# A hybrid layer with sixteen experts: all experts in the unrolled part, a loop for further visits only, the last sum scaled ahead of it, and the opening transfers in another order

## The chip, the cores and the metric

The kernel runs on one core of a Trainium2 chip. The metric is the device time of one execution in microseconds, the median over several runs. A profile of one execution, taken by the hardware profiler, goes with it.

## The reference, cut to what matters

One transformer layer is computed for a prompt of 128 tokens and a sample of 256 tokens (model width 1024), all in float32. The part around the change is the opening and the mixture of experts at the end:

```python
def context_layer(x, c_ctx, lw):            # the sample's layer has the same form, with its own c
    sh1, sc1, g1, sh2, sc2, g2 = modulation(c_ctx[None, :], lw['w_mod'], lw['b_mod'])  # silu(c) @ w_mod + b_mod
    h = rms_norm(x, lw['norm1_g']) * (1.0 + sc1) + sh1
    mix, h_final, ckv, k_rope = token_mixer(h, ...)   # h @ w_in, then a gated recurrence and attention
    x = x + g1 * mix
    h = rms_norm(x, lw['norm2_g']) * (1.0 + sc2) + sh2
    x = x + g2 * hier_moe(h, lw)

def hier_moe(h, lw):   # a group of four experts by argmax, in it the best two, weights `combine` [tokens, 16]
    for e in range(16):
        he = silu(xt @ exp_w1[e]) * (xt @ exp_w3[e])        # 1024 -> 512
        out = out + combine[:, e:e + 1] * (he @ exp_w2[e])  # 512 -> 1024
```

## The kernel before

The program is written engine by engine, each with its own list of instructions and hand-set semaphores. The stages follow one another: the modulation and the first norm; the products with `w_in`; the recurrence; attention; the output products; the second norm and routing; the experts. SP issues nearly all weight transfers, in the order of `stream_plan`, into a ring of four slots of 2 MB; a chunk whose slot was used before waits until the last product that read it is done. `psum_plan` fixes the order in which TensorE fills the eight PSUM banks and names the engine that empties each.

**The opening.** SP issues chunk `mod` 0, waits for the constants and for the eleven transfers of small vectors (`vec_in`), and then issues `mod` 1, the tokens `x`, `mod` 2, `mod` 3 and the four chunks of `w_in` (`xrnn` 0, `xrnn` 1, `qlat`, `kvlat`). ScalarE issues the constants, the vectors and two cache transfers at its start. POOL issues, after its memsets, eight transfers of the recurrence's block weights, six vectors spread to all partitions and two of the router's weights, through its own queue. When `mod` 3 is there, its product is copied, turned (`modT`) and made into `scale1`; TensorE has meanwhile turned the normed tokens (`hT`, eight blocks of 128 features). VectorE empties the eight blocks with scale and shift, two instructions each, and the first product with `w_in` (`xrnn` 0, line 1351) waits for all eight. VectorE runs the 28 small instructions of `softplus_cols` before it comes to `modT`.

**The experts.** A visit (`unit`) handles up to 64 tokens of one expert. Its tokens are gathered by a product with a 0/1 map (`gather`), the up products with `w1` and `w3` follow (lines 1495 and 1496, eight blocks of rows, weights loaded in halves), then the map is turned (line 1504), `hid` = silu times the other product is turned (line 1522), and the down product with `w2` follows (line 1532). ScalarE and VectorE weight its result into `ye`; `scatter` (line 1482) spreads it over the 384 tokens in six products of 128x512, in the next visit, and VectorE adds the six pieces to `acc` (`add_scattered`). Visits alternate between two sets of weights. The first `STATIC` = 15 visits are unrolled; while one runs, the tokens of a later one are gathered, a quarter per visit. The rest is a loop on all engines over a count read from memory: expert 15 first, then one visit for each full 64 tokens by which an expert overflows. Every looped visit uses weight set 1 and gathers the tokens of the next by `gather_more` (line 1473, 48 groups of products) between its map and its hidden part. The copy of a map into `SWT` waits, in the last unrolled visit and in the loop, for all scatters of the visit before:

```python
act.wait_ge(sc_done, 6 * k if more or k == STATIC - 1 else 6 * max(k - 1, 0))
```

After the last visit come six scatters, six adds, and for each of the three token tiles a multiplication by the gate (`bc`) and an addition to `x2`, both of 128x1024 on VectorE, then one store of 512 KB per tile.

Of the kernel before, what the change touches and what calls it, by code (L numbers as in the profile page):

```python
# [5 lines left out]
ALU = mybir.AluOpType  # L6
# [23 lines left out]
STATIC = NE - 1  # L30
MORE = 12
# [31 lines left out]
def psum_plan():  # L63
# [5 lines left out]
    g += [("hT", f, "dve") for f in range(KT)]  # L69
# [63 lines left out]
def hybrid_step(nc, io, y_prompt, y_sample, new_ckv, new_krope, new_state):  # L133
# [10 lines left out]
    with ExitStack() as ctx:  # L144
# [128 lines left out]
        nrf, pcur = small(1), small(NT)  # L273
        nri = mem[:, at[0]:at[0] + 1].bitcast(I32)
        small(1)
        expert_no = mem[:, at[0]:at[0] + MORE + 1].bitcast(I32)
        small(MORE + 1)
# [61 lines left out]
        def map_of(k):  # L339

            return 1 if k == STATIC - 1 else k % 2

        w1, w3, w2 = ([view(w_at[b][j], *dims) for b in range(2)] for j, dims in enumerate(((KT, HID), (KT, HID), (HB, D))))
        h2_hi = rounded("h2_hi", at_y, NT, D)
# [87 lines left out]
        def out_of(kind, which):  # L432
# [14 lines left out]
        cols_ready, tanhc_ready, silu_ready, hT_ready = (sem(n) for n in (  # L447
            "cols_ready", "tanhc_ready", "silu_ready", "hT_ready"))
# [9 lines left out]
        final = sem("final")  # L458
# [3 lines left out]
        h2hi_ready = sem("h2hi_ready")  # L462
        S_ready, gathered, xe_ready, sil_ready, hid_ready = (sem(n) for n in (
            "S_ready", "gathered", "xe_ready", "sil_ready", "hid_ready"))
        map_turned, swt_ready, slot_ready = sem("map_turned"), sem("swt_ready"), sem("slot_weight_ready")
        h_turned, heT_ready, yhi_ready, ye_ready = (sem(n) for n in ("hidden_turned", "heT_ready", "yhi_ready", "ye_ready"))
        pos_cur, twice_ready = sem("pos_cur"), sem("twice_ready")
# [6 lines left out]
        def _(sp):  # L474
# [4 lines left out]
            for n, (kind, c) in enumerate(chunks):  # L479
# [63 lines left out]
            units = sp.value_load(nri[0:1, :], min_val=1, max_val=MORE)  # L543
            with sp.Fori(0, units) as i:
                e = sp.value_load(expert_no[0:1, bass.ds(i, 1)], min_val=0, max_val=NE - 1)
                unit_loads(1, STATIC // 2 + i, e)


        @block.gpsimd
        def _(pool):  # L550
# [6 lines left out]
            pool.wait_ge(zeroed, 6)  # L557
            lv = lruw.rearrange("p (j k) m -> p j k m", k=4)
# [36 lines left out]
            pool.memset(acc, 0.0).then_inc(acc_step, 1)  # L595


        @block.scalar
        def _(act):
# [18 lines left out]

            rows(va_row, BMOD, io["b_mod"][0])
            rows(va_row, N1, io["norm1_g"][0])  # L620
            rows(va_row, N2, io["norm2_g"][0])
            rows(va_row, CVEC, io["c_ctx"])
            rows(va_row, CVEC + KT, io["c"][0])
# [6 lines left out]
            act.dma_start(ckv[:, 3, 0:KVL], io["cache_mla_ckv"][0, 0]).then_inc(cache_in, 16)  # L630
            act.dma_start(ckv[:, 3, KVL:CK], io["cache_mla_krope"][0, 0]).then_inc(cache_in, 16)

# [10 lines left out]
            act.activation(rs[:, 0:NT], ss[:, 0:NT], ACT.Sqrt, scale=1.0 / D, bias=eps).then_inc(root, 1)  # L643

            for n, (kind, which, who) in enumerate(plan):
# [17 lines left out]
                if kind == "mod":  # L663
                    if which >= 2:
                        act.wait_ge(filled, done("modT", which - 2))
                    act.activation(mrow[which % 2], b[:, :], ACT.Copy).then_inc(freed["act"], 1)
                if kind == "xrnn":
# [130 lines left out]
            def unit(k, b, n, more):  # L798
# [4 lines left out]
                act.wait_ge(sc_done, 6 * k if more or k == STATIC - 1 else 6 * max(k - 1, 0))  # L803
                act.activation(SWT[1 if more else map_of(k)], banks[1][:, 0:NTOK + 2], ACT.Copy).then_inc(swt_ready, 1)
                act.wait_ge(h_turned, k + 1)
                act.activation(heT, banks[0][:, 0:HB * T].rearrange("p (f t) -> p f t", t=T), ACT.Copy).then_inc(heT_ready, 1)  # L806
                if more:
                    act.wait_ge(gathered, k + 2)
                    act.activation(xe[1][:, :, T * (QUAD - 1):T * QUAD], banks[2].rearrange("p (f s) -> p f s", s=T), ACT.Copy).then_inc(xe_ready, 1)
                elif k < NE - QUAD:  # L810
# [13 lines left out]
            for k in range(STATIC):  # L824
                unit(k, k % 2, k // 2, False)
# [766 lines left out]
```

## Time and profile before

| what | value |
|---|---|
| median of 3 runs | 806.9 us (806.24 to 807.08) |
| the profiled execution, its own time | 806.84 us |
| its span, first to last instruction | 805.0 us |
| mean granted TensorE clock | 0.938 of full speed |
| busy share of the span: PE, VectorE, ScalarE, POOL | 89%, 49%, 32%, 13% |

The span is what the profiler's times run over; 1.84 us of the execution lie outside it. Busy shares are averages over stages with different limits, so a change is read from its own stage. A line number in a row can be that of a helper.

### The profile page before, as it was taken

To read this page: it belongs to the slowest core of one execution; us is meant where nothing else is said; L and a number is where in the kernel's file an instruction comes from. 1 tells how busy PE (TensorE), PEld (TensorE's weight loads), DVE (VectorE), ACT (ScalarE), POOL (GpSimd) and SP (SyncE) were. 2 spreads that over 40 slices of the span, in tenths; PEclk is the share of its full clock that TensorE was granted. 3 is DMA by queue.
4 is the path that set the end of the run, shared out by engine and by line. 5 is a ranking of instruction groups with operands and counts; after the bars stand their busy time and mean duration, and the time that the engine had idled before them with its cause. 6 is when DMAs were issued, how large, how long until landed. Compare 5 with 4: busy or idle time off the path is not lost.

```text
span 805.0 us, 8977 instructions
## 1 busy us (share of the span) xinstructions
PE 718.0 (89%) x3292; PEld 431.0 (54%) x3292; DVE 397.0 (49%) x814; ACT 257.8 (32%) x479; POOL 102.8 (13%) x67
## 2 busy tenths in 40 slices
PE   2479999999899969999997995999999999998992
PEld 0145565555565625878996774545445445333661
DVE  0344413777765556545217656255634435434226
ACT  0301117777455533334333333222222212211100
POOL 7000000000000084403545510000000000000000
PEclk9889999999999985999999997999999999999676
DMA  9982237583400410030446119599999999999501
GB/s 266 373 303 95 94 133 260 203 297 114 178 0 1 163 46 1 1 105 1 151 157 247 49 48 394 225 393 397 392 393 394 397 393 392 394 396 388 200 25 78
DMA packets 76728, 171.81 MB, mean 213 GB/s; under 512 B 2984, under 2 KB 5648, under 8 KB 76688
## 3 DMA queue, kind: packets, MB, share of 16 engines
q1 hardware_dynamic: 74496, 167.52, 56.3%
q0 software_dynamic: 688, 1.57, 1.0%
q10 hardware_dynamic: 1504, 2.18, 0.7%
q8 instruction: 26, 0.43, 0.2%
q14 instruction: 14, 0.11, 0.0%
HBM read 169.53 MB, written 1.73 MB: 213 GB/s over the span
## 4 chain that ended last, share of the span: by engine, by line
PE 38%; DVE 5%; DMA 5%; SPq 3%; issue 2%; ACT 1%; POOL 1%; DVEq 0%; ACTq 0%
PE bank L1495 12%; PE bank L1532 7%; PE bank L1464 3%; DVE mem L848 3%; PE bank L1297 2%; PE bank L1482 2%; PE bank L1298 2%; PE bank L1299 2%; PE bank L1473 2%; DMA mem<-in_exp_w 2%; SPq L516 2%; DMA mem<-in_w_out 1%; POOL ring_r L592 1%; DMA mem<-in_w_in 1%; PE bank L1504 1%
## 5 line engine op out<-in xcount | busy, mean ns | idle before, releaser
L1351 PE MATMUL bank<-mem 128*128 128x384 f32 x384 | 132.3, 502 | 7.7 <-DVE mem L853 4.8
L848 DVE TENSOR_TENSOR mem<-mem,bank 128x512 f32<-128x512 f32 (+1 forms) x119 | 74.4, 682 | 106.6 <-ACT mem L801 90.1
L848 DVE TENSOR_TENSOR mem<-mem 128x386 f32<-128x386 f32 (+13 forms) x183 | 99.8, 551 | 47.2 <-ACT mem L694 18.6
L1495 PE MATMUL bank<-mem 128*64 128x512 f32 x272 | 120.0, 593 | 2.3 <-DMA mem<-in_exp_w 1.5
L1496 PE MATMUL bank<-mem 128*64 128x512 f32 x272 | 120.0, 593 | 0.0
L1351 PEld LDWEIGHTS bank<-mem 128*128 128x128 f32 x384 | 73.7, 196 | 64.1 <-ACT mem L689 5.9
L1495 PEld LDWEIGHTS bank<-mem 128*64 128x64 f32 x272 | 37.0, 137 | 80.2 <-issue 75.1
L592 POOL TENSOR_TENSOR ring_r<-mem,ring_r 128x1024 fp32r<-128x1024 f32 x28 | 68.6, 2473 | 84.4 <-ACT ring_r L660 84.1
L1532 PE MATMUL bank<-mem 128*64 128x512 f32 x272 | 68.0, 646 | 3.3 <-ACT mem L806 3.3
L856 DVE SCALAR_TENSOR_TENSOR ye<-bank,mem,ye 64x512 fp32r<-64x512 f32 x34 | 25.5, 749 | 51.0 <-ACT ye L819 50.3
L819 ACT ACTIVATE ye<-bank,mem 64x512 fp32r<-64x512 f32 x34 | 23.2, 682 | 69.4 <-PE bank L1532 69.0
L1532 PEld LDWEIGHTS bank<-mem 128*64 128x64 f32 x272 | 19.5, 148 | 43.0 <-issue 37.8
L801 ACT ACTIVATE mem<-bank 64x512 f32<-64x512 f32 x17 | 10.0, 588 | 96.1 <-PE bank L1496 96.1
L1482 PE MATMUL bank<-ye,SWT 128*128 128x512 f32 x102 | 35.8, 455 | 5.3 <-DVE ye L856 2.4
L590 POOL CAST y_hi<-mem 128x768 fp32r<-128x768 f32 x4 | 4.1, 1036 | 268.6 <-DVE mem L848 268.6
L1496 PEld LDWEIGHTS bank<-mem 128*64 128x64 f32 x272 | 37.0, 137 | 0.0
L1319 PE MATMUL bank<-mem 128*32 128x512 f32 x192 | 28.2, 714 | 9.6 <-DMA mem<-in_w_mod 6.9
L856 DVE SCALAR_TENSOR_TENSOR mem<-mem 128x386 f32<-128x386 f32 (+3 forms) x63 | 33.7, 540 | 3.3 <-ACT mem L635 1.4
L660 ACT ACTIVATE ring_r<-mem 128x1024 fp32r<-128x1024 f32 x24 | 24.6, 1053 | 29.6 <-DMA mem<-in_w_in 17.7
L852 DVE TENSOR_SCALAR mem<-mem 128x1 f32<-128x1 f32 (+2 forms) x69 | 31.4, 457 | 2.3
L856 DVE SCALAR_TENSOR_TENSOR mem<-mem,bank 128x384 f32<-128x384 f32 x16 | 8.8, 551 | 38.3 <-PE bank L1299 38.3
L1357 PE MATMUL bank<-mem 128*128 128x384 f32 (+1 forms) x96 | 27.3, 446 | 0.0
(221 smaller groups left out, 1145.1 us busy)
## 6 DMA issues: line engine op xcount, KB each, us to landing
mem<-in_exp_w SPq DMA_DIRECT2D x102, 1024.0 KB, 14.1
mem<-in_w_mod SPq DMA_DIRECT2D x12, 2048.0 KB, 8.5
mem<-in_w_in SPq DMA_DIRECT2D x8, 2048.0 KB, 8.4
mem<-in_w_o_rnn SPq DMA_DIRECT2D x2, 2048.0 KB, 10.9
mem<-in_w_out SPq DMA_DIRECT2D x2, 2048.0 KB, 10.0
mem<-in_x_sample SPq DMA_DIRECT2D x2, 1024.0 KB, 11.3
mem<-in_w_o_mla SPq DMA_DIRECT2D x1, 2048.0 KB, 7.5
mem<-in_w_in SPq DMA_DIRECT2D x1, 1536.0 KB, 16.1
```

The costliest lines, as they stand in the source:

```text
L592: pool.tensor_tensor(lo, whole, hi.bitcast(F32), ALU.subtract).then_inc(lo_made["pool"], 1)
L660: act.activation(hi, whole, ACT.Copy).then_inc(hi_made["act"], 1)
L848: return dve.tensor_tensor(out, a, b, op, **kw)
L852: return dve.tensor_scalar(out, a, s1, None, op0)
L856: return dve.scalar_tensor_tensor(out=out, in0=a, scalar=s, in1=b, op0=op0, op1=op1)
L1319: mm = pe.matmul(b[g:g + 32, :], silu_c[:, f, :], w[:, f, :], start=(f < 4), stop=(f >= 4))
L1351: mm = pe.matmul(b[:, 0:NTOK], w[:, f, P * (which % 4):P * (which % 4) + P], hT[:, f, :], start=(f == 0), stop=(f == KT - 1))
L1357: mm = pe.matmul(b[:, 0:width], hT[:, f, which * P:which * P + P], w[:, f, :], start=(f == 0), stop=(f == KT - 1))
L1482: pe.matmul(banks[4 + m % 4][:, :], SWT[b][:, t * P:t * P + P], ye[:, 512 * hf:512 * hf + 512], start=True, stop=True)\
L1495: pe.matmul(banks[0][0:T, :], xk[:, f, :], w1[b][:, f, :], start=(f == 0), stop=(f == KT - 1))
L1496: mm = pe.matmul(banks[0][T:2 * T, :], xk[:, f, :], w3[b][:, f, :], start=(f == 0), stop=(f == KT - 1))
L1532: mm = pe.matmul(banks[1][T * hf:T * hf + T, :], heT[:, f, :], w2[b][:, f, 512 * hf:512 * hf + 512], start=(f == 0), stop=(f == HB - 1))
```

## The change

Opening: SP no longer waits before `mod` 1. POOL waits for `mod` 3 to land before it issues its sixteen transfers. ScalarE issues the two conditions' vectors first and the cache transfers only after the first norm's root. The eight `hT` blocks are emptied by VectorE and ScalarE in turn, the first `w_in` product waits block by block, and `softplus_cols` runs just ahead of the first convolution.

Experts: sixteen visits are unrolled, the loop holds further visits only and runs at least once; it uses weight set 0, which is given back by visit 14. A looped visit gathers its own tokens at its start, ahead of the scatters of the visit before. In visit 15 and in the loop the scatters of the visit before stand ahead of and between the two halves of the up products ("early").

End: while the looped visit runs, POOL (tiles 0 and 1) and VectorE (tile 2) write `total` = `acc` times gate plus `x2`. After the last visit each scattered piece is multiplied by the gate on VectorE and added to `total`: upper half rows on VectorE, lower half rows on POOL. Stores go by half rows of 256 KB.

```diff
-STATIC = NE - 1
-MORE = 12
+STATIC = NE
+MORE = 13
...
-    g += [("hT", f, "dve") for f in range(KT)]
+    g += [("hT", f, "act" if f % 2 else "dve") for f in range(KT)]
...
-                if n == 1:
-                    sp.wait_ge(const_in, 16)
-                    sp.wait_ge(vec_in, 16 * 11)
...
-                unit_loads(1, STATIC // 2 + i, e)
+                unit_loads(0, STATIC // 2 + i, e)
...
             pool.wait_ge(zeroed, 6)
+            pool.wait_ge(loaded[slot_of(("mod", 3))], 16 * loads(chunk_no[("mod", 3)]))
...
+            with pool.Fori(0, units) as i:
+                pool.wait_ge(acc_step, 6 * (STATIC + i) + 1)
+                for t in range(2):
+                    pool.tensor_tensor(total[:, t, :], acc[:, t, :], bc[:, t, :], ALU.mult).then_inc(out_scaled, 1)
+                    pool.wait_ge(out_scaled, 2 * i + t + 1)
+                    pool.tensor_tensor(total[:, t, :], total[:, t, :], x2[:, t, :], ALU.add).then_inc(before_last, 1)
+            pool.wait_ge(before_last, 2 * units + 1)
+            for t in range(NT):
+                pool.wait_ge(scaled, 2 * t + 1)
...
+                pool.tensor_tensor(total[:, t, 0:512], total[:, t, 0:512], acc[:, t, 0:512], ALU.add).then_inc(final_low, 1)
...
+                if kind == "hT" and who == "act":
...
+                        act.activation(hT[:, f, lo:hi], b[:, lo:hi], ACT.Identity, scale=scale1[:, f, c:c + 1], bias=mcol[:, SH1 + f, c:c + 1])\
...
-                act.wait_ge(final, t + 1)
...
-                act.dma_start(dst, x2[:, t, :]).then_inc(stored, 16)
+                for hf, ready in ((1, final_high), (0, final_low)):
+                    act.wait_ge(ready, t + 1)
+                    act.dma_start(dst[:, 512 * hf:512 * hf + 512], total[:, t, 512 * hf:512 * hf + 512]).then_inc(stored, 16)
...
-                        softplus_cols()
...
+                    if j == 0:
+                        softplus_cols()
...
-                    chain(ts(nrf, order[:, OVER * NE - 1:OVER * NE], 1.0, ALU.add))
+                    chain(ts(nrf, order[:, OVER * NE - 1:OVER * NE], 1.0, ALU.max))
...
+                if i is not None or k == STATIC - 1:
+                    add_scattered(k - 1)
+                if i is not None:
+                    dve.wait_ge(acc_step, 6 * k + 1)
+                    tt(total[:, 2, :], acc[:, 2, :], bc[:, 1, :], ALU.mult).then_inc(out_dve, 1)
+                    dve.wait_ge(out_dve, 2 * i + 1)
+                    tt(total[:, 2, :], total[:, 2, :], x2[:, 2, :], ALU.add).then_inc(out_dve, 1)
                 dve.wait_ge(sil_ready, k + 1)
                 tt(hid, hid, banks[0][T:2 * T, :], ALU.mult).then_inc(hid_ready, 1)
...
+            for m in range(6):
+                t, hf = m // 2, m % 2
+                seg = slice(512 * hf, 512 * hf + 512)
+                dve.wait_ge(sc_done, 6 * (STATIC + units - 1) + m + 1)
+                tt(acc[:, t, seg], banks[4 + m % 4][:, :], bc[:, min(t, 1), seg], ALU.mult).then_inc(scaled, 1)
+                if hf == 1:
+                    dve.wait_ge(scaled, m + 1)
+                    tt(total[:, t, seg], total[:, t, seg], acc[:, t, seg], ALU.add).then_inc(final_high, 1)
...
-                    if kind == "xrnn" and which == 0:
-                        pe.wait_ge(hT_ready, KT)
-                        pe.wait_ge(*out_of("hT", KT - 1))
...
+                        if kind == "xrnn" and which == 0:
+                            pe.wait_ge(hT_ready["act" if f % 2 else "dve"], f // 2 + 1)
+                            pe.wait_ge(*out_of("hT", f))
...
+                early = i is not None or k == STATIC - 1
...
+                if i is not None:
+                    pe.wait_ge(twice_ready, k + 1)
+                    gather_more()
+                if early:
+                    pe.wait_ge(ye_ready, 2 * k)
+                    scatter(k - 1, before, 0, 4)
...
                     if f % 4 == 3:
                         mm.then_inc(w_used[b], 1)
+                    if f == 3 and early:
+                        scatter(k - 1, before, 4, 6)
```

## Rows read from the trace of the kernel before

**Rows 1.** The page: the costliest group of up products, over the whole run
```profile
L1495 PE MATMUL bank<-mem 128*64 128x512 f32 x272 | 120.0, 593 | 2.3 <-DMA mem<-in_exp_w 1.5
```

**Rows 2.** The timeline, opening: start, us, engine, line, count, [idle before <- releaser]
```profile
0.72 10.27 SPq L508 DMA_DIRECT2D mem<-in_w_mod  x2
...
35.78 0.17 DVE L852 TENSOR_SCALAR mem<-mem 128x16 f32<-128x16 f32 x1
...
39.32 0.16 PEld L1319 LDWEIGHTS bank<-mem 128*32 128x32 f32 x8 [0.17 <-DMA mem<-in_w_mod]
...
42.52 2.78 PE L1333 MATMUL bank<-mem 128*128 128x128 f32 x24
...
43.55 6.26 DVE L853 TENSOR_SCALAR mem<-bank,mem 128x128 f32<-128x128 f32 x16
...
50.06 25.16 PE L1351 MATMUL bank<-mem 128*128 128x384 f32 x68 [4.76 <-DVE mem L853]
...
58.48 0.28 ACT L671 ACTIVATE mem<-bank 128x128 f32<-128x128 f32 x1 [16.57 <-PE bank L1351]
...
59.14 0.48 DVE L853 TENSOR_SCALAR mem<-mem 128x386 f32<-128x386 f32 x1 [9.33 <-ACT mem L672]
...
63.64 0.28 ACT L671 ACTIVATE mem<-bank 128x128 f32<-128x128 f32 x1 [4.61 <-PE bank L1351]
```

**Rows 3.** DMA queues, first 30 us: POOL's packets, MB, share of 16 engines
```profile
q0 software_dynamic: 688, 1.57, 26.0%
```

**Rows 4.** DMA issued at 0.7 us: KB, us to landing
```profile
mem<-in_w_mod SPq DMA_DIRECT2D x1, 2048.0 KB, 9.0
```

**Rows 5.** DMA issued between 10 and 11.2 us: the second chunk
```profile
mem<-in_w_mod SPq DMA_DIRECT2D x1, 2048.0 KB, 13.9
```

**Rows 6.** Busy time by stretch: us, PE, PEld, DVE, ACT, POOL, clock, DMA share, GB/s
```profile
639.40:654.00 14.60, 14.60 (x78) 6.76 (x77) 6.43 (x12) 3.25 (x7) 0.00 (x0) 1.00 1.04 393
```

**Rows 7.** The same view, 2 us within the first looped gather
```profile
746.00:748.00 2.00, 2.00 (x11) 2.00 (x11) 0.33 (x1) 0.00 (x0) 0.00 (x0) 0.50 1.05 385
```

**Rows 8.** Timeline of TensorE, visits 13 to 16 and the last scatters
```profile
711.86 3.65 PE L1532 MATMUL bank<-mem 128*64 128x512 f32 x16
...
728.70 5.24 PE L1532 MATMUL bank<-mem 128*64 128x512 f32 x16 [0.92 <-ACT mem L806]
...
737.57 0.64 PE L1495 MATMUL bank<-mem 128*64 128x512 f32 x1 [0.20 <-DMA mem<-in_exp_w]
...
755.50 5.49 PE L1532 MATMUL bank<-mem 128*64 128x512 f32 x16 [0.94 <-ACT mem L806]
...
781.50 6.14 PE L1532 MATMUL bank<-mem 128*64 128x512 f32 x16 [0.94 <-ACT mem L806]
790.08 2.96 PE L1482 MATMUL bank<-ye,SWT 128*128 128x512 f32 x6 [2.44 <-DVE ye L856]
```

**Rows 9.** The chain that ended last: a pair of up products, a looped gather
```profile
740.79 0.42 PE bank L1495
...
743.88 8.93 PE bank L1473 x48
```

**Rows 10.** Timeline of ScalarE: the map's copy in visit 14
```profile
727.88 0.49 ACT L804 ACTIVATE SWT<-bank 128x386 fp32r<-128x386 f32 x1 [3.35 <-PE bank L1482]
```

**Rows 11.** Timeline of VectorE from the last weighting of `ye` on
```profile
788.41 1.53 DVE L856 SCALAR_TENSOR_TENSOR ye<-bank,mem,ye 64x512 fp32r<-64x512 f32 x2 [6.88 <-ACT ye L819]
790.91 3.67 DVE L848 TENSOR_TENSOR mem<-mem,bank 128x512 f32<-128x512 f32 x6 [0.97 <-PE bank L1482]
794.62 7.27 DVE L848 TENSOR_TENSOR mem<-mem 128x1024 f32<-128x1024 f32 x6
```

**Rows 12.** Timeline of POOL around 450 us
```profile
443.95 10.39 POOL L592 TENSOR_TENSOR ring_r<-mem,ring_r 128x1024 fp32r<-128x1024 f32 x4 [3.52 <-ACT ring_r L660]
```

**Rows 13.** Timeline of VectorE in the same stretch
```profile
446.36 8.52 DVE L848 TENSOR_TENSOR mem<-mem 128x512 f32<-128x512 f32 x3
...
455.52 0.69 DVE L848 TENSOR_TENSOR mem<-mem 128x512 f32<-128x512 f32 x1
```

More of the change, by code:

```diff
@@ L339, in map_of @@
         def map_of(k):
-            return 1 if k == STATIC - 1 else k % 2
+            return 0 if k == STATIC - 1 else k % 2
         w1, w3, w2 = ([view(w_at[b][j], *dims) for b in range(2)] for j, dims in enumerate(((KT, HID), (KT, HID), (HB, D))))
+        total = view(ring_at[1], NT, D)
         h2_hi = rounded("h2_hi", at_y, NT, D)
@@ L457, in hybrid_step @@
             "scale2_ready", "h2T_low_ready", "h2T_high_ready", "sel_ready", "exact_ready", "route_exp"))
-        final = sem("final")
+        before_last, scaled, final_low, final_high = (sem(n) for n in (
+            "sum_before_last", "last_scaled", "final_low_half", "final_high_half"))
         stored = sem("stored")
@@ L796, in _, with unit @@
             act.wait_ge(stored, 16 * 3)
-            def unit(k, b, n, more):
+            def unit(k, b, n, i):
+                if i is not None:
+                    for h in range(2):
+                        act.wait_ge(gathered, NE + 2 * i + h + 1)
+                        act.activation(xe[0][:, 4 * h:4 * h + 4, 0:T], banks[2 + h][:, 0:4 * T].rearrange("p (f s) -> p f s", s=T), ACT.Copy)\
+                           .then_inc(xe_ready, 1)
                 act.wait_ge(w_used[b], 4 * n + 2)
@@ L1031, in _ @@
                         ins = stt(out[:, :, 1], mcol[:, row:row + KT, 1], 1.0, va[:, nrm:nrm + KT], ALU.add, ALU.mult)
+                        ins.then_inc(scale1_ready if which == 3 else scale2_ready, 1)
                         if which == 3:
-                            chain(ins)
-                        else:
-                            ins.then_inc(scale2_ready, 1)
-                elif kind == "hT":
+                            dve.wait_ge(scale1_ready, 1)
+                elif kind == "hT" and who == "dve":
                     f = which
@@ L1468, in gather_more @@
             def gather_more():
[L1470 to L1475 removed]
+                for h in range(2):
+                    for f in range(4 * h, 4 * h + 4):
+                        for part in (h2_hi, h2_lo):
+                            for t in range(NT):
+                                mm = pe.matmul(banks[2 + h][:, T * (f % 4):T * (f % 4) + T], part[:, t, f * P:f * P + P], twice[:, t, 0:T],
+                                               start=(part is h2_hi and t == 0), stop=(part is h2_lo and t == NT - 1))
+                    mm.then_inc(gathered, 1)
             def scatter(k, b, first, end):
@@ L1498, in unit @@
                         mm.then_inc(w_used[b], 1)
-                if before is not None:
+                    if f == 3 and early:
+                        scatter(k - 1, before, 4, 6)
+                if before is not None and not early:
                     pe.wait_ge(ye_ready, 2 * k)
@@ L1508, in unit @@
                 mm.then_inc(map_turned, 1)
-                if before is not None:
+                if before is not None and not early:
                     scatter(k - 1, before, 0, 4)
-                if i is not None:
-                    pe.wait_ge(twice_ready, k + 2)
-                    gather_more()
-                elif k < NE - QUAD:
+                if i is None and k < NE - QUAD:
                     if u == 0:
@@ L1523, in unit @@
                 mm.then_inc(h_turned, 1)
-                if before is not None:
+                if before is not None and not early:
                     scatter(k - 1, before, 4, 6)
```

116 lines of the change are left out of this document (63 added, 53 removed).

## The prediction

> **What bounds the kernel now.** I read the page first, then the opening and the end as timelines, the stretches of both in the view of busy time by stretch, the DMA view, and last the chain that ended last. The reader should see four things.
>
> First, there are 17 visits, not 16: the up products stand with 272 instructions, 16 a visit [rows 1]. Fifteen are unrolled, so the loop runs twice, for expert 15 and for one overflow. After the change sixteen are unrolled and the loop runs once: the work stays 17 visits, and what goes is one looped gather's place on the path.
>
> Second, in the opening TensorE waits on DMA. SP's second issue ends at 10.99 us [rows 2], held by the wait for the small vectors, and `mod` 3 lands at 39.3 us, when its weight load starts after a DMA wait [rows 2]. The first `w_in` product starts at 50.06, after 4.76 us without work, when VectorE has emptied the last `hT` block [rows 2].
>
> Third, an unrolled visit takes 14.6 us with TensorE busy throughout and the DMA engines full at 393 GB/s [rows 6]. The stage is bound by TensorE with DMA just behind: in visit 15 the second half of the weights is waited for 0.20 us [rows 8].
>
> Fourth, the loop and the end are chains. Visit 15 lasts from 733.94 (728.70 + 5.24) to 760.99, 27.05 us, visit 16 from there to 787.64, 26.65 us [rows 8], with TensorE at half clock (0.50, that is 1.2 of 2.4 GHz) in the gather [rows 7]. From 787.64 to the span's end at 805.0, 17.36 us, almost all is VectorE: weighting, six adds, six full-row operations of 1.21 us (7.27 / 6) [rows 11].
>
> All sums are against the profiled execution's 806.84 us; the median, 806.9, is 0.06 above it.
>
> **Opening.** Up to `mod` 3 SP moves four chunks of 2048 KB and 1536 KB of `x`: 9.96 MB, 25.3 us at 393 GB/s [rows 6]. The first chunk landed 9.0 us after its issue [rows 4], 3.6 more than its 5.3 us of transfer; I take these 3.6 us for starting and for sharing with the small vectors. So `mod` 3 lands at 0.7 + 25.3 + 3.6 = 29.6 in place of 39.3. The steps from landing to the start of the `hT` products stay 3.2 us (39.32 to 42.52), these last 2.78 [rows 2]: TensorE is ready for `w_in` at 35.6. The emptying hides: VectorE takes 0.78 us a block (6.26 / 8), ScalarE's copy of 128 columns takes 0.28 [rows 2], two engines share the blocks, and the product follows block by block.
>
> The weights of `xrnn` 0 come next on SP's queue: 29.6 + 5.3 = 34.9 if nothing interferes. But POOL's sixteen transfers now start at 29.6 too. They took 26.0% of the 16 engines' first 30 us [rows 3], 7.8 us, and when they ran beside the second chunk it needed 13.9 us to land [rows 5]. All of them ahead of `xrnn` 0 gives 42.7, none 34.9, where TensorE's 35.6 decides. I take the middle, 38.8, as POOL's packets start some time after these weights and then compete. **Opening: 50.06 − 38.8 = −11.3 us.** Bounds −7.4 and −14.5; and the first output block took 8.42 us to its emptying (50.06 to 58.48) where the next came 5.16 us later [rows 2], so if TensorE, having waited less, keeps its clock, up to 3.3 more: −17.8.
>
> At nothing: `softplus_cols`, 28 instructions of 0.17 us with short waits, some 5.3 us, starting at 35.78, moves into VectorE's 9.33 idle us before the first convolution [rows 2] (price 5.3 without that cover). POOL's transfers are read after eight output blocks of 5.16 us, the moved cache transfers later still. The shift carries on, since DMA is full again only in the expert stage, whose start moves with it.
>
> **Visit 14.** Its map copy no longer waits for all scatters of visit 13; ScalarE stood 3.35 us before it [rows 10], TensorE's down product 0.92 [rows 8]. I take −0.9. The product itself took 5.24 us after that gap, against 3.65 in visit 13 [rows 8]; I take the 1.6. **−2.5 us**, bounds 0 and −2.5.
>
> **Visit 15.** Unrolled, it is a visit of 14.6 us [rows 6] without a gather quarter but with silu, `hid` and the copies uncovered, which I set equal. New is the wait at its start: the scatters stand first, and `ye` is ready 2.3 us after the down product (787.64 to 789.94), the scatter at 2.44 [rows 8, 11]. Queued behind are all its up products. The pause may cost clock; the opening's 3.3 us is the most that a pause cost, I take 2.5. 14.6 + 2.4 + 2.5 = 19.5 against 27.05: **−7.5 us**; bounds −10.0 (no clock lost) and −5.1 (3.3 and a down product of 5.24). DMA does not bind: visit 14 ends at 731.4, the second half is wanted after 2.4, four scatters (1.0: the last six took 2.96 at half clock [rows 8]), eight pairs of 0.42 [rows 9] and two scatters (0.5), at 738.7, and landed at 737.57 [rows 8]. Visit 16's weights follow on the full queue (set 0 is free since visit 14): 5.3 us for the rest of visit 15's, first half 5.3 later, at 748, wanted at about 760.
>
> **Visit 16.** The same parts as before (gather 8.93 [rows 9], up products, down product of 6.14 at half clock [rows 8]), in another order: 26.65 us. The `hid` multiplication (512 columns, as the 0.69 of [rows 13]) and the silu before it, taken as long, used to be covered by the map and scatters ahead of the gather; now they stand open: +1.4. And VectorE has two operations on `total` tile 2 in front of the `hid` multiplication, while POOL works on tiles 0 and 1. What that does the trace shows at 446 us: three VectorE operations with both inputs in SBUF took 8.52 us, 2.84 each, while POOL ran four of its own at 2.60 [rows 12, 13]; the same operation took 0.69 once POOL was done [rows 13]. Each waits out a running POOL operation. If VectorE starts first, `hid` is reached after 1.21 + 2.60 + 1.21 = 5.0 us in place of 2.4; 2.6 us of this the second half of up products would hide either way. So +2.4, and +5.0 if POOL starts first. I take VectorE first. **+3.8 us**; bounds −2 (no waiting, less half clock in the gather) and +8.
>
> The Trainium skill says the same from the other side ("SBUF — State Buffer", section "Who interferes with whom"): a VectorE instruction with two SBUF inputs and a GpSimd instruction that reads SBUF exclude each other for a whole instruction, and whichever issues first makes the other wait. The rows at 446 us agree; by the rule with POOL first the sum below would be 2.6 us longer.
>
> POOL's four operations take 4 × 2.60 + 2.4 = 12.8 us from the last add, `ye` of visit 16 is ready about 15 us after it: hidden, with 2.4 to spare.
>
> **End.** Six multiplications read PSUM (0.61 each, 3.67 / 6 [rows 11]), three additions of half rows (half of 1.21) and POOL's three (half of 2.60) share `total`'s tiles. With the exclusion each tile takes 0.6 + 1.4 + 0.6 = 2.6 us: 7.9 in all. 2.44 to the scatter, 0.83 to the first result (790.08 to 790.91), 7.9, 0.5 for a second store's issue and the 3.1 us that lay behind VectorE's last (801.89 to 805.0): 14.8 against 17.36. **−2.5 us**; without the exclusion 5.7 for 7.9, −4.8.
>
> Sum: −11.3 − 2.5 − 7.5 + 3.8 − 2.5 = −20.0. **806.84 − 20.0 = 786.8 us.**
>
> **Rivals.**
> - *Opening early, no exclusion.* `xrnn` 0 at 35.6 with the clock kept (−6.5) and VectorE and POOL out of each other's way (−4.7): 776, with parts of it 772 to 780. For it: little of POOL's traffic is issued yet when these weights move. Against: rows 13. Chance 0.2.
> - *POOL in the way twice.* Its transfers all ahead of `xrnn` 0 (+3.9), POOL first in visit 16 (+2.6), clock lost in visit 15 (+2.4): 795, 794 to 799. For it: rows 5. Against: the queues would have to favour POOL throughout. Chance 0.17.
> - *Slower: POOL's sums become the end.* The place is the last stage's wait for `before_last`. Past the 2.4 us to spare, each us more per POOL operation costs four there and 1.5 in the end, 5.5; the gain of 20 is gone at about 2.6 + 4.1 = 6.7 us an operation. The only rows are at 2.60 with VectorE in contention, so 0.03.
> - *The loop is empty and still runs once*: not here, since 17 visits were counted.
>
> The forecast, 780 to 794, gets 0.58; 0.02 is left for no change. For 8 in 10 I reach half into both neighbours: 776 to 797. Faster by over 0.2% (what a measurement can tell here): 0.95, within 0.2%: 0.02, slower: 0.03.
>
> **What would show it.** The second `mod` issue right behind the first; the first `w_in` product near 39, waiting for DMA and not for VectorE; one gather of 48 groups; visit 15 some 19.5 us, the last visit about 30; VectorE's additions to `total` at two to three times their own length beside POOL; 14.8 us from the last down product to the end. The prediction fails if the weights of `xrnn` 0 land elsewhere than 35 to 43, if the pauses in visits 15 and 16 cost more clock than the opening's, or if POOL runs late.

## The result and the profile after

The changed kernel takes 775.5 us (median of four runs, 773.79 to 776.21) against 806.6 us (804.34 to 807.08): a ratio of 0.9617, 95% interval 0.9598 to 0.9636. The forecast was 786.8 us, with a range of 776 to 797: the sign is right, the time lies 0.5 us below the range, and the gain of 31.1 us is half as large again as the 20.0 predicted. The profiled execution of after took 773.79 us, its span is 771.7. In the rows PE stands for TensorE's products, PEld for its weight loads, DVE for VectorE, ACT for ScalarE; SPq and ACTq are the transfers that SP and ScalarE issue.

There are still 17 visits, as the up products on the page show (answers to [rows 1]):

```profile
L1553 PE MATMUL bank<-mem 128*64 128x512 f32 x272 | 122.6, 603 | 2.2 <-DMA mem<-in_exp_w 1.4
```

The opening, as a timeline of all engines (answers to [rows 2]):

```profile
6.43 8.37 SPq L510 DMA_DIRECT2D mem<-in_w_mod  x2
...
30.05 0.16 PEld L1359 LDWEIGHTS bank<-mem 128*32 128x32 f32 x8 [0.47 <-DMA mem<-in_w_mod]
...
30.66 1.54 POOL L566 DMA_DIRECT2D mem<-in_lru_wa  x2 [25.28 <-DMA mem<-in_w_mod]
...
33.25 2.78 PE L1373 MATMUL bank<-mem 128*128 128x128 f32 x24
...
34.28 3.18 DVE L880 TENSOR_SCALAR mem<-bank,mem 128x128 f32<-128x128 f32 x8
34.34 3.32 ACT L689 ACTIVATE mem<-bank,mem 128x128 f32<-128x128 f32 x8 [1.70 <-DVE mem L883]
...
35.87 9.52 PE L1391 MATMUL bank<-mem 128*128 128x384 f32 x29
...
41.23 0.28 ACT L695 ACTIVATE mem<-bank 128x128 f32<-128x128 f32 x1 [3.57 <-PE bank L1391]
```

The weight load of `mod` 3 waits for DMA until 30.05 (39.32 before). The first `w_in` product has no idle time in front of it: it starts at 35.87 (50.06 before), while VectorE and ScalarE are still emptying `hT`. Its first block is emptied at 41.23, 5.36 us after the start (8.42 before), so the clock is kept too. The weights it uses were issued at 18.29; the DMA view of 17 to 20 us gives 17.2 us to their landing, at 35.5:

```profile
mem<-in_w_in SPq DMA_DIRECT2D x1, 2048.0 KB, 17.2
```

Busy time by stretch, opening and the last visit's gather (the third figure from the right is the granted clock, the last GB/s; answers to [rows 6, 7]):

```profile
34.00:36.00 2.00, 2.00 (x20) 2.00 (x19) 1.93 (x7) 1.66 (x5) 2.00 (x4) 1.00 1.08 334
36.00:38.00 2.00, 2.00 (x8) 1.20 (x7) 1.93 (x7) 1.66 (x5) 2.00 (x5) 1.00 1.05 247
...
732.00:734.00 2.00, 2.00 (x20) 2.00 (x20) 1.50 (x2) 0.75 (x2) 0.00 (x0) 1.00 1.03 407
734.00:736.00 2.00, 2.00 (x20) 2.00 (x19) 0.00 (x0) 0.38 (x1) 0.00 (x0) 1.00 0.91 363
736.00:738.00 2.00, 2.00 (x10) 1.77 (x10) 0.56 (x1) 0.38 (x1) 0.00 (x0) 0.64 0.37 147
```

POOL's packets lower the rate only from about 35 us on, when the first `w_in` weights are in. In the gather the clock is 1.00, that is 2.4 GHz, until it is nearly over.

TensorE in visits 14 to 16 (answers to [rows 8]; lines 1589 the down products, 1523 and 1533 the scatters, 1514 the gather):

```profile
708.43 3.65 PE L1589 MATMUL bank<-mem 128*64 128x512 f32 x16
714.57 1.19 PE L1523 MATMUL bank<-ye,SWT 128*128 128x512 f32 x4 [2.48 <-DVE ye L883]
...
727.62 3.65 PE L1589 MATMUL bank<-mem 128*64 128x512 f32 x16 [0.47 <-ACT mem L835]
731.21 0.52 PE L1514 MATMUL bank<-twice,h_hi 128*128 128x64 f32 x3
...
736.63 2.06 PE L1523 MATMUL bank<-ye,SWT 128*128 128x512 f32 x4
...
750.15 0.62 PE L1579 MATMUL bank<-mem 64*128 64x64 f32 x4 [2.28 <-DVE mem L875]
751.33 6.47 PE L1589 MATMUL bank<-mem 128*64 128x512 f32 x16 [0.55 <-ACT mem L835]
760.24 2.81 PE L1533 MATMUL bank<-ye,SWT 128*128 128x512 f32 x6 [2.44 <-DVE ye L883]
```

Visit 14's down product runs 3.65 us without a wait ahead of it (0.92 and 5.24 before). Visit 15 lasts from 712.08 (708.43 + 3.65) to 731.27, 19.2 us; the new wait of 2.48 us is there. Visit 16 lasts to 757.80, 26.5 us; its gather takes 5.4 us (731.21 to 736.63). The 8.93 of [rows 9] belong to the gather of visit 15 in the kernel before; that of visit 16 took 8.2 there (770.50 to 778.73):

```profile
770.50 0.52 PE L1473 MATMUL bank<-twice,h_hi 128*128 128x64 f32 x3 [0.89 <-DVE twice L852]
...
778.73 0.69 PE L1522 MATMUL bank<-mem 64*128 64x64 f32 x4
```

From 757.80 to the end of the span are 13.9 us.

VectorE and POOL in the last visit and at the end (two timelines; answers to [rows 11 to 13]):

```profile
744.70 4.58 DVE L875 TENSOR_TENSOR mem<-mem 128x1024 f32<-128x1024 f32 x2
749.32 0.69 DVE L875 TENSOR_TENSOR mem<-mem,bank 64x512 f32<-64x512 f32 x1
750.04 1.48 DVE L1207 COPY mem<-mem 128x3 f32 x1
...
753.92 2.83 DVE L879 TENSOR_SCALAR twice<-mem 128x128 fp32r<-128x128 f32 x3
...
760.91 1.29 DVE L875 TENSOR_TENSOR mem<-bank,mem 128x512 f32<-128x512 f32 x2 [0.82 <-PE bank L1533]
762.23 1.34 DVE L875 TENSOR_TENSOR mem<-mem 128x512 f32<-128x512 f32 x1
...
767.30 1.25 DVE L875 TENSOR_TENSOR mem<-mem 128x512 f32<-128x512 f32 x1
```

```profile
744.75 3.45 POOL L606 TENSOR_TENSOR mem<-mem 128x1024 f32<-128x1024 f32 x1 [282.46 <-DVE mem L875]
...
761.74 1.28 POOL L614 TENSOR_TENSOR mem<-mem 128x512 f32<-128x512 f32 x1 [5.46 <-DVE mem L875]
...
766.74 1.26 POOL L614 TENSOR_TENSOR mem<-mem 128x512 f32<-128x512 f32 x1 [1.23 <-DVE mem L875]
```

VectorE begins its two sums on tile 2 at 744.70, POOL its first at 744.75; the two take VectorE 4.58 us, and the `hid` multiplication for which TensorE stands 2.28 us idle comes after them. At the end each half-row addition of VectorE takes 1.25 to 1.34 us, beside POOL's: it starts about 0.5 us behind POOL's and ends 0.55 us behind POOL's end (763.57 against 763.02, 768.55 against 768.00), so it waits POOL's out.

Where the 33.3 us between the spans (805.0 and 771.7) lie, against the terms of the forecast:

| stretch | predicted | measured | from |
|---|---|---|---|
| opening, to the first block emptied | −11.3 | −17.25 | 58.48 to 41.23 |
| visit 14 | −2.5 | −2.5 | wait 0.92, product 5.24 to 3.65 |
| visit 15 | −7.5 | −7.9 | 27.05 to 19.2 |
| visit 16 | +3.8 | −0.1 | 26.65 to 26.5 |
| end | −2.5 | −3.5 | 17.36 to 13.9 |
| between opening and visit 14 | 0 | −2.1 | rest |
| sum | −20.0 | −33.3 | |

No term of the change stands for the −2.1, and it is no more than executions differ by: those of the runs below that share this opening start visit 14's down product anywhere from 708.43 (this one) to 712.02 us. From 180 to 220 us, for one stretch, the mean granted clock was 0.96 in the execution of before and 1.00 in that of after. The execution profiled is the fastest of the four; by the medians the gain is 31.1.

### The profile page after: what moved, and what is told of

It reads as the page before. It is cut to its first block, busy times and chain, and to the rows that moved or that the text cites. A ratio compares the mean times of both kernels' runs of the same rounds, so it can differ in the third digit from the quotient of the medians.

```text
span 771.7 us, 8867 instructions
## 1 busy us (share of the span) xinstructions
PE 699.9 (91%) x3244; PEld 417.0 (54%) x3244; DVE 402.0 (52%) x803; ACT 261.2 (34%) x487; POOL 118.1 (15%) x75
## 4 chain that ended last, share of the span: by engine, by line
PE 40%; DMA 5%; DVE 5%; issue 2%; ACT 2%; POOL 1%; SPq 0%; DVEq 0%; ACTq 0%
PE bank L1553 14%; PE bank L1589 8%; PE bank L1504 3%; PE bank L1523 3%; DVE mem L875 3%; PE bank L1337 3%; PE bank L1338 2%; PE bank L1339 2%; DMA mem<-in_exp_w 2%; DMA mem<-in_w_out 2%; POOL ring_r L595 1%; DMA mem<-in_w_in 1%; PE bank L1514 1%; PE bank L1473 1%; PE bank L1564 1%
## 5 line engine op out<-in xcount | busy, mean ns | idle before, releaser
L1391 PE MATMUL bank<-mem 128*128 128x384 f32 x384 | 127.6, 488 | 2.9 <-DVE mem L875 2.9
L875 DVE TENSOR_TENSOR mem<-mem,bank 128x512 f32<-128x512 f32 (+1 forms) x113 | 70.8, 683 | 94.5 <-ACT mem L830 82.3
L1391 PEld LDWEIGHTS bank<-mem 128*128 128x128 f32 x384 | 71.6, 190 | 56.6 <-ACT mem L713 5.9
L606 POOL TENSOR_TENSOR mem<-mem 128x1024 f32<-128x1024 f32 x2 | 5.9, 2934 | 282.5 <-DVE mem L875 282.5
L1523 PE MATMUL bank<-ye,SWT 128*128 128x512 f32 x96 | 32.7, 442 | 5.3 <-DVE ye L883 2.5
L678 ACT ACTIVATE ring_r<-mem 128x1024 fp32r<-128x1024 f32 x24 | 24.6, 1052 | 29.6 <-DMA mem<-in_w_in 17.3
L883 DVE SCALAR_TENSOR_TENSOR mem<-mem,bank 128x384 f32<-128x384 f32 x16 | 8.8, 552 | 38.2 <-PE bank L1339 38.2
```

The lines of the kernel that those rows point to most:

```text
L678: act.activation(hi, whole, ACT.Copy).then_inc(hi_made["act"], 1)
L875: return dve.tensor_tensor(out, a, b, op, **kw)
L883: return dve.scalar_tensor_tensor(out=out, in0=a, scalar=s, in1=b, op0=op0, op1=op1)
L1391: mm = pe.matmul(b[:, 0:NTOK], w[:, f, P * (which % 4):P * (which % 4) + P], hT[:, f, :], start=(f == 0), stop=(f == KT - 1))
L1523: pe.matmul(banks[4 + m % 4][:, :], SWT[b][:, t * P:t * P + P], ye[:, 512 * hf:512 * hf + 512], start=True, stop=True)\
```

## The experiments

All are the changed kernel with one edit, if not said otherwise, and are compared with its 775.5 us; the intervals are of the ratio to the kernel before. Four runs each. The four runs of one kernel spread over 1.6 to 5 us, so a difference of medians of 1 or 2 us is not shown by the times alone; there the trace has to show it.

### The opening

**The opening alone.** The kernel before, with the opening's edits of the change and nothing else (its experts and its end stay).

> The kernel before with the opening's four edits alone, experts and end as before. Theory A: 9.3 us from the earlier landing of mod 3, 4.9 from the gap, 3.1 from the clock, 17.3 in all: 789.3. Rival B (the opening is worth what was predicted, and the rest of the gain lies behind it): 806.6 - 11.3 = 795.

Measured 788.8 us, ratio 0.9767 (0.974 to 0.9797): −18.0 us, as theory A has it. The first `w_in` product starts at 36.21. So the opening is worth 18 by itself, and the experts and the end, by difference, 13.3, where the forecast had 11.3 and 8.7.

**POOL's transfers at the start.**

```diff
-            pool.wait_ge(loaded[slot_of(("mod", 3))], 16 * loads(chunk_no[("mod", 3)]))
```

> The changed kernel, with POOL's sixteen opening transfers issued at the start again. Theory A (the order of transfers decides: what is issued ahead of mod 3 delays it by its whole share, and what is issued at mod 3's landing reaches the engines too late to delay the first w_in chunk): mod 3 lands some 7.8 us later than the changed kernel's 30.05, the first w_in product starts near 43, the time is 775.5 + 7.5 = 783. Rival B (the prediction's pricing: POOL's transfers cost the opening about half their share wherever they stand): mod 3 late by 7.8 but the first w_in chunk no longer disturbed, so net +4, 779 to 780.

Measured 784.7 us, ratio 0.9731 (0.9713 to 0.975): 9.2 us lost, theory A in kind, though the delay is 9.46 us and not 7.8: `mod` 3 lands at 39.51 and the first product starts at 45.33, both 9.46 later. With POOL's packets in front, `mod` 3 lands as late as before the change (39.3), though SP no longer waits: taking SP's wait away gains nothing here unless POOL's transfers are moved back too.

**SP's wait put back**, POOL still behind `mod` 3.

```diff
+                if n == 1:
+                    sp.wait_ge(const_in, 16)
+                    sp.wait_ge(vec_in, 16 * 11)
```

> The changed kernel, with SP's wait for the constants and small vectors ahead of mod 1 put back. Theory A (every idle stretch of DMA ahead of mod 3 is paid in full): mod 1 is issued at about 11.3 in place of 1.3, DMA stands idle from about 8.5 to 13, mod 3 lands 4 to 5 us later, the time is about 780. Rival C (POOL's deferral alone gave the opening its gain, the wait was hidden under POOL's traffic): no change, 775.5.

Measured 778.8 us, ratio 0.9657 (0.9641 to 0.9673): 3.2 us lost, `mod` 3 lands 3.23 later (33.28). Theory A's 4 to 5 is a little high.

**VectorE alone empties `hT`**, and the first product waits for all eight blocks.

```diff
-    g += [("hT", f, "act" if f % 2 else "dve") for f in range(KT)]
+    g += [("hT", f, "dve") for f in range(KT)]
```

> The changed kernel, with the eight hT blocks emptied by VectorE alone and the first w_in product waiting for all eight, as before the change. Theory A (a pause of TensorE ahead of w_in costs the pause and then some 3 us at half clock): gap of about 4.8 us comes back, the first output block takes 8.4 us in place of 5.4, +7 to +8, 783. Rival D (the half clock of the first block came from the long wait on DMA before it, not from this pause): +4.8 alone, 780.

Measured 782.4 us, ratio 0.9697 (0.9676 to 0.9718): 6.9 us lost, theory A. Its timeline:

```profile
40.95 21.29 PE L1391 MATMUL bank<-mem 128*128 128x384 f32 x60 [4.77 <-DVE mem L880]
48.08 0.28 ACT L695 ACTIVATE mem<-bank 128x128 f32<-128x128 f32 x1 [15.29 <-PE bank L1391]
```

The pause comes back, 4.77 us, and starts the product 5.08 later; the first block then takes 7.13 us instead of 5.36, so 1.8 us are the clock's. Both are gone in the changed kernel.

**POOL released 6 us earlier**, when `mod` 2 has landed.

```diff
-            pool.wait_ge(loaded[slot_of(("mod", 3))], 16 * loads(chunk_no[("mod", 3)]))
+            pool.wait_ge(loaded[slot_of(("mod", 2))], 16 * loads(chunk_no[("mod", 2)]))
```

> The changed kernel, with POOL's opening transfers released by the landing of mod 2 instead of mod 3, some 6 us earlier. Theory A (the first w_in chunk escaped POOL's traffic only because POOL's packets come some 4 us after their issue): now they meet the end of mod 3 and the whole first w_in chunk; the first w_in product waits for DMA and starts 4 to 7 us later, 780 to 782. Rival E (SP's large transfers go ahead of POOL's small ones whenever both are queued): less than 1 us, 776.

Measured 787.8 us, ratio 0.9771 (0.9731 to 0.981): 12.3 us lost, right in kind for the theory of the sharing, but its 4 to 7 was far too small. The timeline, the landing of the first `w_in` weights (issued at 17.90), and the DMA queues from 31 to 37 us (packets, MB, share of the 16 engines):

```profile
25.19 1.62 POOL L566 DMA_DIRECT2D mem<-in_lru_wa  x2 [19.80 <-DMA mem<-in_w_mod]
...
46.26 16.09 PE L1391 MATMUL bank<-mem 128*128 128x384 f32 x43 [8.63 <-issue]
```

```profile
mem<-in_w_in SPq DMA_DIRECT2D x1, 2048.0 KB, 28.3
...
q0 software_dynamic: 256, 0.72, 58.8%
q1 hardware_dynamic: 300, 0.61, 46.2%
```

The weights land at 46.2 (17.90 + 28.3) instead of 35.5. While both queues have work, POOL's queue passes 256 packets and SP's 300, near one for one: SP's stream gets 0.61 MB in 6 us, 102 GB/s, about a quarter of the 386 to 393 it has alone, and both together only 222. The product starts 10.4 us later than in the changed kernel (46.26 against 35.87), and after its wait of 8.63 us its first block takes 7.4 us (emptied at 53.68) instead of 5.36: 2.1 more for the clock, 12.5 in all. Here bytes are near equal too (0.72 and 0.61 MB); that the packets are what is shared shows in the changed kernel from 46 to 48 us, where POOL's are smaller:

```profile
q1 hardware_dynamic: 142, 0.29, 69.3%
q0 software_dynamic: 122, 0.11, 45.1%
```

The Trainium skill says that each DMA engine goes round the queues that have work, packet by packet ("DMA: Bandwidth & Descriptors", section "Queues, rings and completion order"); the near equal counts agree.

And it shows when the sharing begins: POOL's first issue is at 25.19, the rate falls at about 30. In the changed kernel it is 30.66 and about 35. The weights of `xrnn` 0 land at 35.5, undisturbed, because POOL's packets start some 4.5 us after the first issue, just late enough.

### The clock in the last visit

**A pause ahead of the gather**: it waits for `ye` first.

```diff
                 if i is not None:
+                    pe.wait_ge(ye_ready, 2 * k)
                     pe.wait_ge(twice_ready, k + 1)
                     gather_more()
```

> The changed kernel, with the looped visit's wait for the weighted result of the visit before placed ahead of its gather instead of behind it. Theory F (the clock falls within a gather of small products, and sooner after a pause): pause of 2.4 us and a gather of 8 to 9 us as in the kernel before in place of 5.4, +5 to +6, 781. Rival G (a gather runs at full clock wherever it stands in this order; the half clock of before had another cause): +2.4 alone, 778.

Measured 782.1 us, ratio 0.97 (0.9658 to 0.9743): 6.6 us lost (runs at 780.4, 780.6, 783.6 and 784.1), theory F. Timeline, and a stretch within the gather:

```profile
736.18 0.84 PE L1514 MATMUL bank<-twice,h_hi 128*128 128x64 f32 x3 [2.57 <-DVE ye L883]
```

```profile
738.00:740.00 2.00, 2.00 (x11) 2.00 (x11) 0.00 (x0) 0.00 (x0) 0.00 (x0) 0.50 0.05 18
```

After 2.57 us without work the whole gather runs at half clock, 10.3 us. Not all of this execution's loss is the edit's: visit 15's down product, ahead of the pause, took 5.35 us here (3.65 in the changed kernel), partly at half clock; from 733 us on the clock was 1.00 again, so the gather's half clock follows the pause.

**The gather done twice** (its first result is overwritten by the second).

```diff
-                for h in range(2):
+                for h in (0, 1, 2, 3):
...
-                    mm.then_inc(gathered, 1)
+                    if h >= 2:
+                        mm.then_inc(gathered, 1)
```

> The changed kernel, with the looped visit's 48 groups of gather products run twice in a row with no pause between (the second pass repeats the first). Theory F (the gather itself brings the clock down after some time): the second pass goes at half clock, some 10 us in place of 5.4, and the scatters behind it too, +10, 785. Rival G (only a pause brings it down): +5.4, 781.

Measured 785.4 us, ratio 0.9752 (0.9708 to 0.9797): 9.9 us lost, theory F. The first pass starts at 733.24 and runs at full clock:

```profile
736.00:738.00 2.00, 2.00 (x20) 2.00 (x19) 0.00 (x0) 0.00 (x0) 0.00 (x0) 1.00 0.94 375
738.00:740.00 2.00, 2.00 (x13) 2.00 (x12) 0.00 (x0) 0.00 (x0) 0.00 (x0) 0.60 0.38 147
740.00:742.00 2.00, 2.00 (x11) 2.00 (x11) 0.00 (x0) 0.00 (x0) 0.00 (x0) 0.50 0.01 4
```

TensorE is busy without a gap, and the clock falls all the same, at about the first pass's end: the gather's own run of small matmuls brings it down. That the DMA engines fall idle in the same stretch is not the cause, since the old gather ran at 0.50 with them full [rows 7]. The changed kernel has one gather, and it ends just then.

**A short pause**, as long as the one before the gather in the old kernel (0.91 us there).

```diff
                 if i is not None:
+                    pe.wait_ge(yhi_ready, 2 * k - 1)
                     pe.wait_ge(twice_ready, k + 1)
```

> The changed kernel with the last visit's gather held until ScalarE's first copy of the expert's output before it is done: a pause of some 0.7 to 1.0 us ahead of the gather, about the 0.91 us that stood ahead of it in the kernel before; nothing else is changed. Theory P (such a short pause was enough to cost the gather its clock in the kernel before, and the change gained by taking it away): the granted clock falls within the gather, which takes 8.3 to 10.3 us in place of 5.4, and the time is 3.5 to 5.5 us above the changed kernel's 775.5: 779 to 781. Rival Q (the short pause costs itself alone, and the kernel before lost the clock by what came earlier in its visit): the gather stays at 5 to 6 us, 775.5 to 777.

Measured 778.2 us, ratio 0.965 (0.9633 to 0.9667): 2.7 us lost, between the two.

```profile
735.75 0.52 PE L1514 MATMUL bank<-twice,h_hi 128*128 128x64 f32 x3 [0.93 <-ACT ye L845]
```

```profile
738.00:740.00 2.00, 2.00 (x18) 2.00 (x17) 0.00 (x0) 0.38 (x1) 0.00 (x0) 0.87 0.83 332
740.00:742.00 2.00, 2.00 (x11) 2.00 (x11) 0.00 (x0) 0.00 (x0) 0.00 (x0) 0.50 0.25 100
```

The gather takes 6.9 us (735.75 to 742.64), its last part at half clock; 0.93 for the pause and 1.5 for the clock. The clock falls 3.7 us after the start (739.45), in visit 15's old gather after about 2 (0.89 from 744 to 746, 0.50 from 746 on, start at 743.88), in visit 16's after 2.4 (start at 770.50, groups slower from 772.86). So the short pause explains a part, and what earlier in the old visits cost the rest stays open.

**Visit 15 with four pairs of up products ahead of its scatters.**

```diff
-                if early:
+                if i is not None:
                     pe.wait_ge(ye_ready, 2 * k)
                     scatter(k - 1, before, 0, 4)
...
+                    if f == 3 and early and i is None:
+                        pe.wait_ge(ye_ready, 2 * k)
+                        scatter(k - 1, before, 0, 4)
...
-                    if f == 3 and early:
+                    if f == (5 if i is None else 3) and early:
                         scatter(k - 1, before, 4, 6)
```

The last two scatters of visit 15 move too, behind six pairs instead of four.

> The changed kernel, with visit 15's first half of up products ahead of the scatters of visit 14 instead of behind them. Theory A (the pause of 2.5 us for the weighted result and the 2.3 us of half clock that follow it are the price of the scatters standing first): both go, 3 to 4.5 us faster, 771 to 772.5. Rival H (the second half of visit 15's weights lands only then, so TensorE waits there instead): less than 1 us, 775.

Measured 774.0 us, ratio 0.9614 (0.9576 to 0.9652): −1.5 us, between the two, but with the runs of both kernels overlapping (773.52 to 776.22 here). What the trace shows is that visit 15 shortens from 19.2 to 16.6 us, and that the pause has moved on to the weights:

```profile
720.01 0.64 PE L1553 MATMUL bank<-mem 128*64 128x512 f32 x1 [1.52 <-DMA mem<-in_exp_w]
```

A part is given back further on: the gather loses its clock 4.5 us after its start, within 734 to 736 (0.74), and takes 6.15 us instead of 5.4.

### VectorE and POOL in the last visit and at the end

**The `hid` multiplication ahead of VectorE's two sums** (the two lines are moved up).

> The changed kernel with VectorE's hid multiplication of the last visit ahead of its two operations on total tile 2. Theory I (the two operations wait out POOL's sums and TensorE waits for the hid behind them; in the changed kernel they took 2 x 4.58 / 2 = 4.58 us in all and TensorE stood idle 2.28 us for VectorE): the 2.28 us go, VectorE now reaches the operations behind silu, and they delay the maps and the weighting instead, which have some slack: 1.5 to 3 us less than the changed kernel's 775.5, so 772.5 to 774. Rival J (the idle time is only moved, as the weighting of ye then waits out POOL's sums): 775 to 776.

Measured 776.4 us, ratio 0.964 (0.9585 to 0.9694): nothing gained, rival J. One line of VectorE and one of TensorE:

```profile
756.50 2.31 DVE L1207 COPY mem<-mem 128x3 f32 x1
```

```profile
762.41 2.67 PE L1533 MATMUL bank<-ye,SWT 128*128 128x512 f32 x6 [4.77 <-DVE ye L883]
```

TensorE's wait of 2.28 us for `hid` is gone (0.80 is left), and 4.77 instead of 2.44 stand before the last scatters: now the map's copy of three columns, ahead of the weighting of `ye`, waits out POOL.

**The same, and the map operations last**, behind the weighting of `ye`.

> The changed kernel with VectorE's hid multiplication of the last visit first, its two sums on tile 2 behind it, and the overflow's three map operations behind the weighting of ye; visit 15 and the last six additions stay as they are. Theory R (the map operations, which waited 2.3 us for POOL ahead of the weighting of ye when the hid multiplication alone was moved, were what gave its gain back): the scatters wait 2.4 to 2.6 us for ye instead of 4.77, and 2 to 3 us are gained on the changed kernel's 775.5: 772.5 to 773.5. Rival T (POOL's sums hold the weighting of ye all the same, or the end waits for POOL's tiles): 775 to 776.

Measured 773.9 us, ratio 0.9604 (0.9582 to 0.9627): −1.6 us, the runs (773.41 to 775.79) overlapping with the changed kernel's. The wait ahead of the last scatters is 2.43, and from the gather's start to the end are 38.2 us (40.5 in the changed kernel). Theory R: by the trace its 2 to 3 us are there, by the median a little less. The down product of visit 15 took 5.35 us in this execution, as in the run with the pause, ahead of any edit; the gather behind it kept its clock to the end.

**All six last additions on VectorE**, none on POOL.

> The changed kernel with all six last half-row additions on VectorE and none on POOL. Theory K (VectorE's and POOL's additions exclude each other, so POOL's three, 1.28, 1.26 and 1.26 us, are no gain): VectorE does six multiplications of 0.6 and six additions of some 0.65, 7.5 us, against 7.64 in the changed kernel: 775 to 776. Rival L (POOL's additions run beside VectorE's and take work off it): three more additions of 0.65 on VectorE, 777 to 778.

Measured 776.1 us, ratio 0.9641 (0.9592 to 0.9689): +0.6, no difference by the times, theory K. VectorE's twelve operations, 0.68 or 0.69 each, take 8.05 us (761.91 to 769.96) where nine of them beside POOL's three took 7.64: POOL's share of the work is worth 0.4 us.

**The six last multiplications first**, then VectorE's three additions.

> The changed kernel with VectorE's six last multiplications first (they read PSUM) and its three upper-half additions behind them, so that POOL's first additions run beside multiplications. Theory K (only operations with two SBUF inputs exclude POOL's): two of POOL's three additions are covered by the multiplications, VectorE's additions wait out one at most: six of 0.6, one wait of up to 1.3 and three of 0.65, 5.6 to 6.8 us against 7.64, so 1 to 2 us less: 773.5 to 774.5. Rival M (POOL and VectorE slow each other whatever the inputs, or the later stores take the gain back): 775 to 776.

Measured 775.4 us, ratio 0.9632 (0.9583 to 0.968): no change, rival M. VectorE and the stores issued by ScalarE:

```profile
761.19 3.68 DVE L875 TENSOR_TENSOR mem<-bank,mem 128x512 f32<-128x512 f32 x6 [0.85 <-PE bank L1533]
764.78 2.73 DVE L875 TENSOR_TENSOR mem<-mem 128x512 f32<-128x512 f32 x3
```

```profile
766.34 3.12 ACTq L860 DMA_DIRECT2D out<-mem  x6
```

VectorE takes 6.32 us instead of 7.64, because POOL's additions now run for the most part beside multiplications that read PSUM, at 0.61 us each. But all results come at once and the six stores are issued in a row: 4.7 us lie behind VectorE's last operation (767.51 to 772.2), 3.15 in the changed kernel.

**The gains together**: the earlier products of visit 15, `hid` first with the maps last, multiplications first.

> The changed kernel with three edits: four up products of visit 15 ahead of its first scatters (-1.5 by itself), VectorE's hid multiplication of the last visit first, its sums on tile 2 behind it and the overflow's maps last, and VectorE's last multiplications ahead of its additions. If the three gains add up (-1.5, -1.5 to -3 and -1 to -2): 769 to 771.5. If they take from each other, as a shorter visit 15 makes the gather lose its clock earlier: 772 to 774.

Measured 771.5 us (770.42 to 772.39), ratio 0.9584 (0.9535 to 0.9633): 4.0 us under the changed kernel (2.7 by the two ratios), its slowest run below the changed kernel's fastest, so there is a gain; by the median the three add up, by the ratios they fall a little short, and what the third edit gives here, having given nothing alone, no run shows. In the trace 2.8 us lie in visit 15 (16.4 us) and 1.7 from the gather's start to the end (38.8); visit 14 starts 1.1 later, by chance; the last down product keeps its clock:

```profile
749.62 3.65 PE L1594 MATMUL bank<-mem 128*64 128x512 f32 x16 [0.55 <-ACT mem L835]
```

## Why the prediction was right or wrong

- **Opening, transfers: right.** `mod` 3 was put at 29.6 and landed at 30.05, and the emptying of `hT` is hidden as said.
- **Opening, "I take the middle, 38.8": wrong, and the largest miss.** The product started at 35.87, where TensorE is ready, the bound "none". The reason given, that POOL's packets start some time after these weights, was the right one; the delay of 4.5 us let all but the last half microsecond of them pass. A middle between two ends was a poor choice here, because the sharing is steep: POOL released 6 us earlier puts the start 10.4 us later. −3 of the miss.
- **Opening, clock: left out.** The forecast kept the first block's 8.42 us and set its loss aside as a bound. With the pause gone the block takes 5.36; the run that puts the pause back loses 1.8 of that; where the other 1.3 comes from no run shows. Another −3.
- **Visits 14 and 15: right** (−2.5 and −2.5; 19.5 and 19.2), down to the wait (2.4 and 2.48) and about 2 us of clock behind it.
- **Visit 16, "the same parts as before (gather 8.93)": wrong.** The stretch came out at −0.1 and not +3.8. The gather took 5.4 at full clock where visit 16's own took 8.2 before (the 8.93 named in the forecast is visit 15's), and the pause of 0.89 ahead of it went: −3.7 together. Its price was carried over from a place where a pause stood ahead of it; behind a down product without one, the clock lasts about as long as the gather. A pause of 2.57 takes all of it away, one of 0.93 a part, a second pass gets none. Some 1.4 us are paid behind the gather, where the scatters and the first pairs of up products run at half clock.
- **Visit 16, the exclusion: right in kind, too large by 1.5.** VectorE came first and took 4.58 for the two sums (5.0 said). For silu, `hid` and the exclusion the forecast added 1.4 + 2.4 = 3.8 us; TensorE waited 2.28 for all of them. With `hid` first 0.80 are left, so 0.8 are silu and `hid`, and 1.5 the exclusion.
- **End: right in kind**, 7.64 for 7.9 and 13.9 for 14.8. Here VectorE and POOL do exclude each other: 1.25 to 1.34 us beside POOL, 0.69 without it, and the work done there by POOL is worth 0.4 us. The multiplications that read PSUM run at 0.61 beside POOL. Both agree with the Trainium skill ("SBUF — State Buffer", section "Who interferes with whom"): a VectorE instruction with two SBUF inputs contends with a GpSimd (POOL) instruction that reads SBUF; one with at most one SBUF input, outside the 2-port modes, does not.
- **Rivals.** The time is that of "Opening early, no exclusion" (776), but only its first half is what happened; the exclusion was there, and the full clock of the gather made up for it, so that the two times agree is luck. POOL's sums did not become the end: they were done at 756.28, 4 us before the last scatters.

## What to carry to other kernels

A price taken from a stage in which TensorE had paused need not hold where the pause goes: ask of every moved block of small matmuls what stands right in front of it. Two queues shared the DMA engines near packet for packet here, and beside POOL's many small transfers SP's stream kept a quarter of its rate (102 of 386 GB/s); release such a stream only when the transfer that TensorE waits for is all but in. And where VectorE and POOL exclude each other, move the operation that somebody waits for ahead, then look at what is now behind the same wait.

## What the hardware showed that was not expected

- POOL's packets begin to move some 4.5 us after the first issue (25.19 to about 30, 30.66 to about 35; in the kernel before about 3.5, 5.68 to about 9.2), and then pass near one for one with SP's: 256 and 300 packets in 6 us, with SP at 102 GB/s.
- The granted clock falls under a TensorE that is busy throughout, in the looped gather: 1.00, 0.60, 0.50 in three stretches of 2 us in a row of the doubled gather. When it falls varies: 3.7 us into the gather behind a pause of 0.93, 4.5 with visit 15's products first, about at its end in the changed kernel.
- A copy of three columns (384 numbers in all) took 2.31 us on VectorE beside POOL's sums, and 0.17 after them, when the maps came last.
